# Three expert units loaded by two transfers each, the second over the lowest DMA engines

## What was changed

In gate and up unit 3 of the first half of the third, fifth and seventh expert in the order, the upper rows come by the usual way and the last 32, 16 or 48 rows by a second transfer. Its source is a second copy of those rows in DRAM, in pieces of eight rows with a gap of 64 floats behind each. A piece goes to one DMA engine, from the lowest up, so the second transfer uses the lowest 4, 2 or 6 engines; the first is shared by all sixteen. The second transfer has a semaphore of its own, for which TensorE waits too.

```diff
--- before.py
+++ after.py
@@ -75,6 +75,9 @@
 PER_ITEM = PIECES * (KT_E + DN_UNITS)
 SLOTS = 14
 LATE_SLOTS = 12
+ASIDE = 3
+ASIDE_ROWS = {(2, 0): 32, (4, 0): 16, (6, 0): 48}
+ASIDE_MOST = max(ASIDE_ROWS.values())
 assert KT_D * STRIP == PIECE and E_BLOCKS * DN_UNITS == KT_D * STRIPS
 
 
@@ -97,6 +100,12 @@
     d = down.reshape(e, STRIPS, PIECES, KT_D, STRIP, STRIPS, QUARTER).transpose(0, 2, 3, 5, 1, 4, 6)
     d = d.reshape(e, PIECES, DN_UNITS, E_BLOCKS, P, QUARTER).transpose(0, 1, 2, 4, 3, 5)
     return np.ascontiguousarray(np.concatenate([g.reshape(e, -1, P, E_UNIT), d.reshape(e, -1, P, E_UNIT)], 1))
+
+
+def aside_experts(packed):
+
+    rows = packed[:, ASIDE, P - ASIDE_MOST:].reshape(NEXP, ASIDE_MOST // 8, 8 * E_UNIT)
+    return np.concatenate([rows, np.zeros((NEXP, ASIDE_MOST // 8, 64), np.float32)], 2)
 
 
 def ordinary(i):
@@ -558,6 +567,7 @@
         d_turned = sem("d_turned")
         d_y = sem("d_y")
         unit_in = [sem(f"unit{r}_in") for r in range(SLOTS)]
+        aside_in = sem("aside_in")
         e_used = sem("e_used")
         gu_done = sem("gu_done")
         e_silu = sem("e_silu")
@@ -711,6 +721,13 @@
                 elif n == 13:
                     sp.wait_ge(filled[tile["route"].bank], tile["route"].fill)
 
+            def load_aside(n, e, rows_):
+
+                sp.wait_ge(e_used, n + 1 - SLOTS)
+                sp.dma_start(units[n % SLOTS][0:P - rows_, :], a["experts"][e, ASIDE, 0:P - rows_, :]).then_inc(unit_in[n % SLOTS], 16)
+                src = a["aside"][e, (ASIDE_MOST - rows_) // 8:, 0:8 * E_UNIT].rearrange("k (r c) -> k r c", r=8)
+                sp.dma_start(units[n % SLOTS][P - rows_:, :], src).then_inc(aside_in, 16)
+
             def load(n, e, place):
 
                 if n < SLOTS:
@@ -741,7 +758,9 @@
 
             def load_gate_up(i, c, e):
                 for b in range(KT_E):
-                    if gu_no(i, c, b) >= EARLY:
+                    if b == ASIDE and (i, c) in ASIDE_ROWS:
+                        load_aside(gu_no(i, c, b), e, ASIDE_ROWS[i, c])
+                    elif gu_no(i, c, b) >= EARLY:
                         load(gu_no(i, c, b), e, KT_E * c + b)
 
             def load_down(i, c, e):
@@ -1237,6 +1256,8 @@
                 if isinstance(i, int):
                     n = gu_no(i, c, b)
                     pe.wait_ge(unit_in[n % SLOTS], landed(n))
+                    if b == ASIDE and (i, c) in ASIDE_ROWS:
+                        pe.wait_ge(aside_in, 16 * (1 + sorted(ASIDE_ROWS).index((i, c))))
                     return units[n % SLOTS]
                 at = KT_E * c + b
                 pe.wait_ge(unit_in[at % LATE_SLOTS], late_landed(i, at))
@@ -2423,6 +2444,7 @@
     arrays = {n: np.ascontiguousarray(inputs[n]) for n in _INS}
     arrays["consts"] = constants()
     arrays["experts"] = packed_experts(np.asarray(inputs["expert_w_gate_up"])[0], np.asarray(inputs["expert_w_down"])[0])
+    arrays["aside"] = aside_experts(arrays["experts"])
     arrays["ffn_cols"] = np.ascontiguousarray(
         np.asarray(inputs["ffn_norm"])[DEPTH - 1].reshape(STRIPS, KT_E, STRIP).transpose(0, 2, 1).reshape(P, KT_E))
     build(nc, {n: a.shape for n, a in arrays.items()})
```

## The program it belongs to

```python
def moe_swiglu(h, router_w, w_gu, w_down):
    logits = jnp.einsum('bsd,de->bse', h, router_w, preferred_element_type=jnp.float32)
    top_v, top_i = lax.top_k(logits, EXPERT_TOPK)
    probs = jax.nn.softmax(top_v, axis=-1)
    ...
    for e in range(N_EXPERTS):
        y = y + gate[..., e:e + 1].astype(h.dtype) * swiglu(h, w_gu[e], w_down[e])
    return y
```

## Baseline

| what | us |
|---|---|
| median of 3 runs | 1223.45 |
| lowest and highest run | 1223.13, 1225.37 |
| profiled execution, its own time | 1223.57 |
| span of the profiled execution | 1221.8 |
| TensorE matmuls busy in that span | 1192.9 |
| VectorE, ScalarE busy | 446.1, 381.5 |

### Its profile

The page is one execution under the profiler, slowest core; times in us unless marked ns, Lnnn a source line. Parts: engine busy times, 40 slices in busy tenths (PEclk is TensorE's granted clock), DMA queues, the critical chain, the costliest instruction groups (busy, mean ns, idle before and its releaser), DMA issues.

```text
span 1221.8 us, 27855 instructions
## 1 busy us (share of the span) xinstructions
PE 1192.9 (98%) x12520; PEld 782.3 (64%) x12520; DVE 446.1 (37%) x756; ACT 381.5 (31%) x640; POOL 69.8 (6%) x85
## 2 busy tenths in 40 slices
PE   9999999999999999999999999999999999999976
PEld 7877788888889877787445554545554445455534
DVE  5776665644446676674211111210212012101001
ACT  6598836443437588842000000000000000000000
POOL 0520000000000420000000000000000000000000
PEclk9999999999999999999999999999999999999999
DMA  8643544655445743499999999999999999999994
GB/s 291 214 137 104 172 172 139 241 192 186 141 158 178 239 138 103 152 404 390 400 409 406 421 422 422 421 423 420 423 423 420 422 420 422 422 422 422 423 423 180
DMA packets 73775, 376.31 MB, mean 308 GB/s; under 512 B 7370, under 2 KB 11124, under 8 KB 49076
## 3 DMA queue, kind: packets, MB, share of 16 engines
q1 hardware_dynamic: 72416, 371.04, 77.4%
q0 software_dynamic: 864, 2.36, 0.5%
q10 hardware_dynamic: 372, 1.07, 0.2%
HBM read 372.35 MB, written 2.10 MB: 306 GB/s over the span
## 4 chain that ended last, share of the span: by engine, by line
PE 81%; SPq 9%; DMA 6%; ACT 2%; issue 1%; DVE 1%; DVEq 0%; ACTq 0%
PE ps L1301 24%; PE ps L807 12%; PE ps L809 12%; PE ps L808 12%; PE ps L1334 12%; SPq L720 9%; DMA s_unit<-in_experts_dram 6%; PE ps L1317 1%; PE ps L939 1%; PE ps L992 1%; PE ps L932 1%; PE ps L928 1%; PE ps L965 1%; ACT w_hi L1447 1%; ACT mix L1437 1%
## 5 line engine op out<-in xcount | busy, mean ns | idle before, releaser
L1790 DVE TENSOR_TENSOR w_lo<-raw,w_hi 128x2048 fp32r<-128x2048 f32 (+3 forms) x93 | 197.1, 2125 | 110.9 <-ACT w_hi L1447 110.2
L1301 PE MATMUL ps<-m_unit,eT 128*32 128x352 f32 x2912 | 220.2, 459 | 3.4 <-DMA m_unit<-in_experts_dram 3.4
L1447 ACT CAST w_hi<-raw 128x2048 fp32r<-128x2048 f32 (+3 forms) x93 | 165.5, 1783 | 119.5 <-PE ps L809 107.0
L1301 PE MATMUL ps<-s_unit,eT 128*32 128x352 f32 x2464 | 187.9, 459 | 3.2 <-DMA s_unit<-in_experts_dram 3.2
L807 PE MATMUL ps<-w_hi,hT_hi 128*128 128x512 f32 (+1 forms) x464 | 179.7, 387 | 1.6 <-DVE w_lo L2066 0.9
L809 PE MATMUL ps<-w_hi,hT_lo 128*128 128x512 f32 (+1 forms) x464 | 176.4, 380 | 0.0
L808 PE MATMUL ps<-w_lo,hT_hi 128*128 128x512 f32 (+1 forms) x464 | 175.9, 379 | 0.0
L1735 ACT ACTIVATE e_act<-ps 128x352 f32<-128x352 f32 x42 | 19.5, 464 | 492.8 <-PE ps L1301 492.8
L1301 PEld LDWEIGHTS ps<-m_unit,eT 128*32 128x32 f32 x2912 | 94.3, 110 | 122.7 <-issue 115.5
L1301 PEld LDWEIGHTS ps<-s_unit,eT 128*32 128x32 f32 x2464 | 80.5, 110 | 102.8 <-issue 94.4
L1334 PE MATMUL ps<-m_unit,hidT 128*32 128x256 f32 x1892 | 114.4, 380 | 5.6 <-DMA m_unit<-in_experts_dram 5.0
(11 more groups left out here) (223 smaller groups left out, 1193.3 us busy)
## 6 DMA issues: line engine op xcount, KB each, us to landing
m_unit<-in_experts_dram SPq DMA_DIRECT2D x98, 1408.0 KB, 32.4
s_unit<-in_experts_dram SPq DMA_DIRECT2D x94, 1408.0 KB, 30.8
raw<-in_w_in_dram SPq DMA_DIRECT2D x28, 1024.0 KB, 5.2
raw<-in_dense_w_gate_up_dram SPq DMA_DIRECT2D x20, 1024.0 KB, 5.0
raw<-in_dense_w_down_dram SPq DMA_DIRECT2D x9, 1024.0 KB, 4.8
raw<-in_w_out_dram SPq DMA_DIRECT2D x8, 1024.0 KB, 4.9
raw<-in_w_in_dram SPq DMA_DIRECT2D x8, 672.0 KB, 4.6
raw<-in_w_branch_a_dram SPq DMA_DIRECT2D x4, 1024.0 KB, 5.0
```

The costliest lines, as they stand in the source:

```text
L1301: last = pe.matmul(ps[2 * g + gu][strip(q), 0:PIECE], eT[:, g, STRIP * b:STRIP * (b + 1)], unit[:, at:at + PIECE], start=b == 0, stop=b == ...
L1447: act.copy(w_hi[u % SPLIT][:, 0:SIZE[u]], raw[u % RAW][:, 0:SIZE[u]]).then_inc(hi_ready, 1)
L1790: dve.tensor_tensor(w_lo[q][:, 0:m], raw[u % RAW][:, 0:m], w_hi[q][:, 0:m].bitcast(F32), ALU.subtract).then_inc(split, 1)
```

## Measured

Change in run time: +2.2%.

The kernel with the change took 1250.02 us (median of 5 runs, 1247.37 to 1252.29) against 1223.45 us before: slower, with a ratio of 1.0216 and a 95% interval of 1.0199 to 1.0233. The range given, 1219.5 to 1225.5 us, does not hold it. The profiled execution took 1252.29 us, with a span of 1250.4 us.

A forecast was written before the change was run, and what follows sets the result against it. The prediction took DMA transfers to bound the last stage. From 1223.45 us it subtracted 2.56 us for rows moved off the other ten engines, with extra issues hidden, giving 1220.9 us, range 1219.5 to 1225.5 us.

The forecast's parts named there:

- the price of a row: In the last stage, each DMA engine needs about 0.43 us per 11 KB row, so moved rows cost or save that.
- The strongest way to the other side: At the expert loads' end, engine 0 or 1 is late; 18 more rows add 7.7 us: 1231.1 us; slower had 0.21.
- What bounds the stage: In the last stage, transfers set the time: TensorE needs 2.57 us per unit, then waits 0.81 or 0.95 us.
- The balance: At the expert loads' end, moving rows from ten engines to the lowest six brings the end 2.56 us earlier.
- the lowest engines are all among the early ones: At the expert loads' end, if the lowest engines run dry early, they finish at 1203.7 us, before late ones at 1207.5.
- The issues: At the three split units, three extra issues are hidden, as a unit lands 32.4 us after its issue.

## Afterwards

### Why the prediction was wrong

The forecast was 1220.9 us, 2.56 us faster than before; the kernel took 1250.02 us.

**The main cause.** For 14, 22 and 26 us around the three units that are split by rows the DMA engines, all shown busy, moved 232 GB/s in place of 422, which is a loss of 28.4 us in the profiled execution. About 0.7 us was given back at the end, and the last unit landed 27.6 us later than before. (The profiled executions are 28.7 us apart: from the issue of the result's stores to the end passed 6.3 us in place of 5.2. The medians are 26.6 us apart, as the profiled execution was the slowest of its five.) What decides is which rows the engines load. In one run only half of the second and half of the third unit was loaded, over the lowest eight engines: into rows 0 to 63 the rate stayed at 424 GB/s, into rows 64 to 127 it fell to 274 GB/s. When the two halves changed places the dip went along (278 and 423). A unit split by columns, each part with all 128 rows, cost nothing (421 GB/s). That engines sent to other rows collide there with the engines that are writing in that place is the reading that fits all of this, but it is inferred: the rows read in DRAM changed together with the rows written, and how a collision of some engines slows all sixteen was not tried.

**The step that failed** was the price of a row: "by 0.43 us a row". That price was read where every transfer had 128 rows, so it held only for the rows that each engine writes in such a transfer. The prediction moved rows between engines as if a row were a row wherever it is written. In the second and third slow stretch one row took 0.80 us (median), and not on the low engines alone: in the second, 95 in a hundred rows took longer than 0.45 us. It also took the load of the sixteen engines as the only thing that the change altered, where the rows that each engine writes altered too. Even the first transfer, rows 0 to 95 with six for each engine, cost 4.0 us when it was loaded alone at the first of the units.

**The strongest way to the other side** was put as engine 0 or 1 being late, with 7.7 us more and 1231.1 us. It named the right side for a wrong reason. With the two row ranges kept but equal rows on all engines and no spaced copy, the kernel still took 1252.05 us, so the loss does not need the low engines' load.

**What bounds the stage** was right: the transfers set it in both kernels, and TensorE waits 0.81 us for a unit in both. That is why lost bandwidth came through to the end nearly whole. TensorE had no wait for a unit before 892 us: until the second dip it lived on the units that lay ready.

**The balance** was right in direction and far too large: 2.56 us was forecast and about 0.7 us came. Each engine's report on one of the last units shows it (us after the first engine's):

```
before: 0.0 0.3 0.4 0.5 0.7 1.2 3.2 4.4 12.5 12.8 13.2 13.3 13.5 13.9 14.6 15.7
after:  0.0 0.4 0.5 6.2 8.2 8.4 11.0 11.0 11.9 11.9 12.5 13.3 13.5 13.9 14.9 17.2
```

Eight engines were early before; five of them have moved towards the late ones. But the last engine is later than it was, and the mean distance of the sixteen to the last fell only from 8.2 to 7.5 us. In the run with the same row ranges and equal rows on all engines it was 9.3 us. So, by one trace of each, splitting alone cost about 1.1 us of balance, which the sum had put at nothing, and moving rows won back about 1.8 us.

The sum was also made on the condition that the lowest engines are all among the early ones. When the lowest eight loaded rows 0 to 63 of the third unit, six reported within 2.3 us and two 8.8 and 9.9 us after the first, so two of the eight are late ones. Whether one of these is among the six that got rows stays open, as the records do not name the engines.

**The issues** were rightly taken as hidden: two transfers in place of one, split by columns, ran at 421 GB/s.

**Why the loss was so long** for so little data: the engines drift apart, from about 2 us around the first experts to over 10 us around the last. A split unit is reached by the first engine long before the last has left it, and in this kernel the queue is slow all that time. The first engine had done with the unit ahead of the split one at 699.4, 869.4 and 1043.8 us, and the last engine reported the split one's second transfer at 714.3, 892.0 and 1070.4 us; the slow stretches are 700 to 714, 870 to 892 and 1044 to 1070 us. With the same three splits in earlier experts, where the engines are less far apart, the stretches were 14, 18 and 24 us and the kernel took 1246.78 us; that 3.2 us less is a true gain is not shown, as the two intervals overlap.

### What to carry to other kernels

When a load stream is at the full rate of all engines, keep each transfer at the shape that ran at that rate, here all 128 rows, and if it must be split, split by columns: that was free. A transfer of part of the rows can cost far more than its own bytes, because it slows everything in flight beside it. Where engines have drifted apart, that lasted here from the first engine's arrival to the last one's departure. A DMA share of 1.0 says nothing of the rate: read GB/s beside it, slice by slice.

### What was not expected of the hardware

The sixteen engines fall to about half of their rate together, and few of them are enough: two engines that wrote the last sixteen rows of a unit, with the other rows left out, brought the rate to 253 GB/s over 8 us, with a share of 1.01.

The rows matter by their place. Over eight engines, 32 rows at a time, rows 0 to 63 ran at 424 GB/s and rows 64 to 127 at 274 to 278. The Trainium skill, page "SBUF — State Buffer", section "Door 1: The DMA port swizzle", says that partitions 0 to 63 and 64 to 127 lie on different ports, which carry eight partitions each. By that, engines sent to rows 64 to 127 share ports with whichever other engines write there. The measured rates agree with this, in both orders.

The engines of one queue drift apart steadily: the first and last reports on a unit lay 2.0 us apart at 600 us and 15.7 us apart at the end of the kernel before, in two groups of eight.
